# A decoder layer on one core: the products of a weight chunk are taken block by block, wide and narrow matmuls in turn

**Profile.** One profiled execution on the slowest core, in us unless ns is written; L12 is line 12 of the kernel. 1 busy time (PEld: TensorE's weight loads), 2 busy tenths in 40 slices (PEclk: granted clock), 3 DMA queues, 4 the chain that ended last, 5 costly groups with the idle time before them and its releaser, 6 DMA issues.

```text
span 1925.0 us, 28344 instructions
## 1 busy us (share of the span) xinstructions
PE 1894.8 (98%) x10858; PEld 1650.6 (86%) x10858; DVE 1167.1 (61%) x1289; ACT 889.4 (46%) x1125; POOL 86.7 (5%) x59
## 2 busy tenths in 40 slices
PE   6999999999999999999999999999999999999997
PEld 5888888888888888888888888888888888888886
DVE  7665555665555667676565566656556556555665
ACT  4444444444444446344465555444434444434454
POOL 4000000000000000424000000000000000000001
PEclk9999999999999999999999999999999999999999
DMA  7556565555655556444545565655655555655553
GB/s 257 183 188 195 178 194 192 180 196 183 188 190 185 187 164 213 153 159 148 175 132 175 158 192 177 196 194 177 197 187 185 193 185 189 184 188 195 172 176 111
DMA packets 343729, 349.90 MB, mean 182 GB/s; under 512 B 5872, under 2 KB 341872, under 8 KB 343664
## 3 DMA queue, kind: packets, MB, share of 16 engines
q1 hardware_dynamic: 343232, 348.28, 56.4%
q10 hardware_dynamic: 432, 0.69, 0.1%
HBM read 346.85 MB, written 2.10 MB: 181 GB/s over the span
## 4 chain that ended last, share of the span: by engine, by line
PE 96%; DVE 3%; issue 0%; POOL 0%; DMA 0%; ACT 0%; DVEq 0%; ACTq 0%; POOLq 0%
PE psum L1125 62%; PE psum L1130 31%; DVE x_split L737 1%; DVE w_split L723 1%; PE psum L1177 1%; DVE w_split L789 0%; PE psum L1274 0%; PE psum L1313 0%; PE psum L1248 0%; PE psum L1162 0%; DMA param_sb<-in_params 0%; PE psum L1304 0%; PE psum L1275 0%; PE psum L1259 0%; DVE x_res L1077 0%
## 5 line engine op out<-in xcount | busy, mean ns | idle before, releaser
L1125 PE MATMUL psum<-x_split,w_split 128*128 128x512 f32 x3328 | 1038.2, 397 | 15.8 <-DVE w_split L789 15.1
L723 DVE TENSOR_TENSOR w_split<-w_raw,w_split 128x1024 fp32r<-128x1024 f32 (+1 forms) x668 | 784.2, 1215 | 239.8 <-ACT w_split L471 234.4
L471 ACT ACTIVATE w_split<-w_raw 128x1024 fp32r<-128x1024 f32 (+1 forms) x668 | 655.1, 1030 | 339.6 <-PE psum L1130 339.6
L1130 PEld LDWEIGHTS psum<-x_split,w_split 128*128 128x128 f32 x3328 | 612.7, 189 | 139.0
L1130 PE MATMUL psum<-x_split,w_split 128*128 128x256 f32 x3328 | 641.2, 279 | 0.0
L1125 PEld LDWEIGHTS psum<-x_split,w_split 128*128 128x128 f32 x3328 | 516.5, 189 | 26.8 <-issue 10.0
L1125 PE MATMUL psum<-h_split,w_split 128*128 128x512 f32 x1640 | 507.0, 395 | 0.0
L1130 PEld LDWEIGHTS psum<-h_split,w_split 128*128 128x128 f32 x1640 | 300.3, 188 | 67.7
L478 ACT ACTIVATE lo_sum<-psum 128x512 f32<-128x512 f32 x159 | 95.0, 598 | 532.7 <-PE psum L1125 532.7
L1130 PE MATMUL psum<-h_split,w_split 128*128 128x256 f32 x1640 | 314.7, 279 | 0.0
L1125 PEld LDWEIGHTS psum<-h_split,w_split 128*128 128x128 f32 x1640 | 254.1, 189 | 4.9
(11 more groups left out here) (124 smaller groups left out, 585.5 us busy)
## 6 DMA issues: line engine op xcount, KB each, us to landing
w_raw<-in_ffn_up SPq DMA_DIRECT2D x87, 1024.0 KB, 5.1
w_raw<-in_ffn_gate SPq DMA_DIRECT2D x86, 1024.0 KB, 5.1
w_raw<-in_ffn_down SPq DMA_DIRECT2D x64, 1024.0 KB, 5.4
w_raw<-in_w_in SPq DMA_DIRECT2D x48, 1024.0 KB, 5.1
w_raw<-in_ffn_down SPq DMA_DIRECT2D x32, 768.0 KB, 4.8
w_raw<-in_w_out SPq DMA_DIRECT2D x16, 1024.0 KB, 5.4
x_res<-in_x_t SPq DMA_DIRECT2D x8, 256.0 KB, 5.5
w_raw<-in_ffn_gate SPq DMA_DIRECT2D x8, 256.0 KB, 5.7
```

The costliest lines, as they stand in the source:

```text
L471: nc.scalar.activation(w_split[:, slot % 2, 0, h * half:(h + 1) * half], w_raw[:, slot, h * half:(h + 1) * half], ACT.Copy).then_inc(hi_ma ...
L723: nc.vector.tensor_tensor(w_split[:, slot % 2, 1, part], w_raw[:, slot, part], w_split[:, slot % 2, 0, part].bitcast(F32), ALU.subtract).t ...
L1125: return mm(psum[:, 2 * j + b, :], one, other, start=first, stop=last)
L1130: return mm(psum[:, 2 * j + b, 256:512], one, other, start=False, stop=False)
```

**Timings so far.**

| quantity | value |
|---|---|
| median of 3 runs | 1926.78 us (1925.06 to 1931.01) |
| time of the profiled execution | 1926.78 us |
| its span | 1925.0 us, granted clock 0.995 |
| PE busy | 1894.8 us, 98%, 10858 matmuls |
| DVE busy, ACT busy | 1167.1 us (61%), 889.4 us (46%) |
| chain of waits, PE L1125 and L1130 | 62% and 31% |
| matmuls of 512 columns (L1125) | 3328 + 1640 + 256, mean 397, 395 and 405 ns of one |
| matmuls of 256 columns (L1130) | as many, mean 279 ns of one |
| PE's longest waits in all | 15.1 us for DVE w_split L789 (5 times, at the start), 4.6 us for DVE diag L768 |
| the second chunk of the first strip of the last residual phase (6 blocks k) | its matmuls start at 1848.61 us |

**Computes.**

```python
def _swiglu(x, w_gate, w_up, w_down):
    return (jax.nn.silu(x @ w_gate) * (x @ w_up)) @ w_down
...
x = x + 0.5 * _swiglu(_rmsnorm(x, ffn1_norm[l]), ffn1_w_gate[l], ffn1_w_up[l], ffn1_w_down[l])
u = _rmsnorm(x, mix_norm[l]) @ w_in[l]
...
x = x + jnp.concatenate([a_out, b_out], axis=-1) @ w_out[l]
x = x + 0.5 * _swiglu(_rmsnorm(x, ffn2_norm[l]), ffn2_w_gate[l], ffn2_w_up[l], ffn2_w_down[l])
x = _rmsnorm(x, final_norm[l])
```

**Modification.** The chunk and the separate chunk of the last strip become one function, with one helper for the products of a (b, k) pair. Except in the first two chunks of the kernel, the loop now has b outside and k inside, so all of a chunk's products for one bank come before those for the other. Within a pair the order is high then low where the bank is started, and low then high elsewhere; before, both blocks' high products came ahead of both low ones for each k (the reverse for the last k). The waits for the left operand stand at their k of b = 0 as before. The three products of the last strip keep their order.

```diff
--- before.py
+++ after.py
@@ -1082,62 +1082,53 @@
             pe.sem_inc(chunk_used, USED_CREDIT)
             mm = nc.tensor.matmul
 
-            def merged_products(out, first, last, stationary, moving):
-
-                mm(out[:, 0:256], stationary[0], moving[:, 0, :], start=first, stop=False)
-                mm(out[:, 0:256], stationary[1], moving[:, 0, :], start=False, stop=False)
-                return mm(out[:, 0:256], stationary[0], moving[:, 1, :], start=False, stop=last)
-
-            def merged_chunk(c, slot, j, kn, second, left, block_ready, block_done):
-
-                pe.wait_ge(lo_made, lo_value(c))
-                w = w_split[:, slot % 2, :, 0:kn * STRIP].rearrange("p l (k n) -> p l k n", n=STRIP)
-                for b in range(2):
-                    for k in range(kn):
-                        cols = slice(b * P, (b + 1) * P)
-                        if b == 0 and block_ready is not None and block_ready(k) is not None:
-                            pe.wait_ge(*block_ready(k))
-                        ins = merged_products(psum[:, 2 * j + b, :], not second and k == 0, second and k == kn - 1,
-                                              (w[:, 0, k, cols], w[:, 1, k, cols]), left(k))
-                    if block_done is not None and b == 0:
-                        ins.then_inc(block_done, 1)
-                ins.then_inc(chunk_used, 1)
-
-            def chunk(c, slot, j, kn, second, left, block_ready=None, still=False, first_two=False):
+            def hi_lo_products(out, first, last, stationary, moving, moving_hi, merged):
+
+
+                def high():
+                    return mm(out, stationary[0], moving, start=first, stop=last)
+
+                def low():
+                    return mm(out[:, 256:512], stationary[1], moving_hi, start=False, stop=False)
+                if merged:
+                    moving_lo = moving[:, 1, :]
+                    mm(out[:, 0:256], stationary[0], moving_hi, start=first, stop=False)
+                    mm(out[:, 0:256], stationary[1], moving_hi, start=False, stop=False)
+                    return mm(out[:, 0:256], stationary[0], moving_lo, start=False, stop=last)
+                if first:
+                    high()
+                    return low()
+                low()
+                return high()
+
+            def chunk(c, slot, j, kn, second, left, block_ready=None, still=False, first_two=False, merged=False,
+                      block_done=None):
+
+
 
                 if not first_two:
                     pe.wait_ge(lo_made, lo_value(c))
                 w = w_split[:, slot % 2, :, 0:kn * STRIP].rearrange("p l (k n) -> p l k n", n=STRIP)
-                for k in range(kn):
-                    if first_two and k % 4 == 0:
+                for b, k in [(b, k) for k in range(kn) for b in range(2)] if first_two else \
+                        [(b, k) for b in range(2) for k in range(kn)]:
+                    cols = slice(b * P, (b + 1) * P)
+                    if first_two and b == 0 and k % 4 == 0:
                         pe.wait_ge(even_lo, 2 * c + k // 4 + 1)
-                    if first_two and k % 4 == 2:
+                    if first_two and b == 0 and k % 4 == 2:
                         pe.wait_ge(lo_made, lo_value(c) - (k == 2))
-                    if block_ready is not None and block_ready(k) is not None:
+                    if b == 0 and block_ready is not None and block_ready(k) is not None:
                         pe.wait_ge(*block_ready(k))
                     a = left(k)
                     first = not second and k == 0
                     last = second and k == kn - 1
-
-                    def high(b):
-                        cols = slice(b * P, (b + 1) * P)
-                        one, other = (a[:, 0, cols], w[:, :, k, :]) if still else (w[:, 0, k, cols], a)
-                        return mm(psum[:, 2 * j + b, :], one, other, start=first, stop=last)
-
-                    def low(b):
-                        cols = slice(b * P, (b + 1) * P)
-                        one, other = (a[:, 1, cols], w[:, 0, k, :]) if still else (w[:, 1, k, cols], a[:, 0, :])
-                        return mm(psum[:, 2 * j + b, 256:512], one, other, start=False, stop=False)
-                    if last:
-                        low(0)
-                        low(1)
-                        high(0)
-                        ins = high(1)
+                    if still:
+                        ins = hi_lo_products(psum[:, 2 * j + b, :], first, last,
+                                             (a[:, 0, cols], a[:, 1, cols]), w[:, :, k, :], w[:, 0, k, :], False)
                     else:
-                        high(0)
-                        high(1)
-                        low(0)
-                        ins = low(1)
+                        ins = hi_lo_products(psum[:, 2 * j + b, :], first, last,
+                                             (w[:, 0, k, cols], w[:, 1, k, cols]), a, a[:, 0, :], merged)
+                    if block_done is not None and (b, k) == (0, kn - 1):
+                        ins.then_inc(block_done, 1)
                 ins.then_inc(chunk_used, 1)
 
             def x_block(second):
@@ -1222,21 +1213,16 @@
                         very_last = isinstance(s, int) and s == LAST_STRIP
                         pe.wait_ge(psum_freed, s + 1)
                         pe.wait_ge(*ready[0])
-                        if very_last:
-                            merged_chunk(2 * s, 2 * j, j, kn, False, h_block(0), None, None)
-                        else:
-                            chunk(2 * s, 2 * j, j, kn, False, h_block(0))
+                        chunk(2 * s, 2 * j, j, kn, False, h_block(0), merged=very_last)
                         if ph["g0"] is None and isinstance(i, int) and i + j == 0:
                             sb_values(3)
                         if ph["g0"] is not None:
                             pe.wait_ge(hidden_ready, ph["g0"] + kn - 1)
                         else:
                             pe.wait_ge(sb_ready, 3)
-                        last_ready = lambda k: ready[1] if k == kn - 2 else None
-                        if very_last:
-                            merged_chunk(2 * s + 1, 2 * j + 1, j, kn, True, h_block(1), last_ready, last_block)
-                        else:
-                            chunk(2 * s + 1, 2 * j + 1, j, kn, True, h_block(1), block_ready=last_ready)
+                        chunk(2 * s + 1, 2 * j + 1, j, kn, True, h_block(1),
+                              block_ready=lambda k: ready[1] if k == kn - 2 else None,
+                              merged=very_last, block_done=last_block if very_last else None)
                 loop(pe, ph["bodies"], body, first=ph["g0"] is None, last=ph["norm"] == NORM_FINAL, unroll=2)
```

**Outcome.** Slower: a run takes 0.68% more time than it did.

The changed kernel takes 1942.9 us (1942.41 to 1944.48), the kernel before 1928.31 us beside it (1925.06 to 1931.01). The ratio is 1.0068, 95% interval 1.0055 to 1.0082: slower by 0.7%, outside the range of the prediction and on the other side. Eleven further executions of the changed kernel took 1937.67 to 1944.19 us.

A forecast was written before the change was run, and what follows sets the result against it. TensorE, busy 98% of the span, was taken to bound the kernel. About 8 ns less per four matmuls over 2612 blocks, up to 20 us, with waits adding about 0, led from 1926.8 to 1910 us, range 1898 to 1930.

The forecast's parts named there:

- TensorE bounds the kernel, and all of the effect is on the path: Whole kernel: TensorE is busy 98% of the span, so the gain of up to 20 us is all on the path.
- From one start to the next, narrow to narrow takes 0.119 us and narrow to wide 0.112: Inner blocks of ordinary chunks: without narrow to narrow, about 8 ns less per four matmuls, up to 20 us over 2612 blocks.
- The neighbour times are additive: Matmul stream: start-to-start times by neighbour can be summed for the new order; the gain of up to 20 us rests on this.
- The prediction's own escape: Matmul stream: if the short step only follows a pair of narrow ones, nothing changes and the time stays at 1926.8 us.
- Staying in one bank has no price: Matmuls within one PSUM bank: no price expected, as narrow ones back to back there already run at 0.12 us each.
- The waits for the left operand, which block 0 now meets sooner, add about 0: Block 0 meets its input waits up to 2.1 us sooner; all were expected to hold, adding about 0.
- The tightest, for the last hidden strip: Input wait of block 0: strip final at 1849.87, TensorE would ask for it at 1850.01, so it just holds.
- The way to the other side: Alternating widths in one bank costs 2 ns on each of 10400 matmuls, 21 us, giving 1948 us; chance of slower 0.12.

**Why the prediction was wrong.**

The main cause: a stream in which 512-column (wide) and 256-column (narrow) matmuls alternate can run at two paces, 346.7 or 353.3 ns for a pair of one wide and one narrow, and can keep whichever it has for hundreds of microseconds; the old order (two wide, two narrow) runs at 348.3 ns in between. In the changed kernel each output block of a strip's first chunk begins wide, narrow, narrow, wide, and in the FFN phases this leaves 7 of the 32 pairs of a strip at the fast pace and 23 at the slow one. (In the w_out phase the same code has 23 fast and 7 slow, and a strip takes 11.140 us.) A full strip there takes 11.260 us instead of 11.167, and the mean over 500 us of the first FFN is 351.7 ns a pair instead of 348.8. The two FFNs account in this way for 11.9 of the 14.8 us by which the span grew. Another 2.4 us came in the projections and the attention, of which 1.7 us is, as an estimate, TensorE's lower clock for 3.4 us longer in that one execution. Four versions show that it is the order of widths: with widths in turn the kernel takes 1942.9 us in one PSUM bank and 1943.5 us with the bank changing each pair; with widths in twos it takes 1930.6 us in one bank and about 1928.5 us in two. Where in TensorE the two paces come from no trace here shows.

Point by point:

- TensorE bounds the kernel, and all of the effect is on the path: right. PE's longest waits stayed the same (14.8 and 4.6 us against 15.1 and 4.6), and the end moved by what the pairs cost, with the small part of the clock.
- From one start to the next, narrow to narrow takes 0.119 us and narrow to wide 0.112, so an order without narrow to narrow saves 8 ns in four matmuls, 20 us in all: this is the step that failed, first as a reading. (Its own figures give 7 ns and 18 us.) The start of a weight load had been taken for the start of the matmul ahead of it. In the block that was read the three narrow and wide matmuls start at 1079.471, 1079.587 and 1079.700, the weight load at 1079.590: it lags its matmul by 3 ns, which makes one step look 3 ns too long and the next 3 ns too short. Between matmuls themselves the trace before has means of 115.8 ns for narrow to narrow and 116.5 ns for narrow to wide (100 to 600 us). There was no gain to be had from neighbours. The rows had a warning: two narrow matmuls cover 0.39 us where one takes 0.28, so the second starts at 0.11, not at 0.12.
- The neighbour times are additive, so that they can be carried over to another order: this failed too. With the measured means the new order would cost 699 ns for four matmuls, as against 698 before; it costs 693 at the one pace and 707 at the other. A step is not a property of two neighbours: in the slow pace wide to narrow takes 241, 236 and 233 ns in turn, and in the fast pace of a kernel in which every pair runs wide then narrow always 230 (between 100 and 600 us). The prediction's own escape, that nothing changes if the times are not additive, left out that they can end on the worse side.
- Staying in one bank has no price: nearly right. With the old order of widths, in twos, one bank instead of two cost 0.14% (0.03 to 0.25%), and part of that may be its extra places where equal widths meet.
- The waits for the left operand, which block 0 now meets sooner, add about 0: right. None of them appears among the waits of after. The tightest, for the last hidden strip of the second FFN, was forecast to hold by 0.14 us. In the version with every pair wide then narrow, 0.3% faster than the kernel before, it and the same wait in the first FFN missed by some 70 ns each. Behind both stalls the pace was the slow one, in the first FFN for 73 us, and that cost more than the stall.
- The way to the other side, that alternating widths in one bank costs a few ns for each accumulation and gives 1948 us: right in kind and near in size (1942.9), but held to be the unlikely case. Its reason was wrong in two parts: the cost is not tied to the bank, and it is not one of every alternation, which at the fast pace is cheaper than the old order.

The pace as a state that is kept has its strongest proof in one pair. A kernel in which every pair runs wide then narrow takes 1921.4 us, 0.31% less than the kernel before, most of it at 346.7 ns. With a single pair of each FFN reversed it takes 1935.2 us, and in its trace the reversed pair of the second FFN is where 346 becomes 353.3 ns, for 560 us and 9.4 us of time. What stays open is when such a place changes the pace. One more reversed pair in each FFN of the changed kernel was expected to save 13 us, but left the pace as it was (1940.7 us). In the profiled execution of the 1935.2 us version the reversed pair of the first FFN changed nothing either, nor did a stall of 67 ns, at the same wait at which 71 ns went with a switch in the 1921.4 us version.

The Trainium skill, "TensorE: Matmul & The Clock Gate", section "Wait — 56ns, not 53.3ns?", has back-to-back matmuls of N columns start N / 2.4 GHz + about 2.5 ns apart once warm. As an estimate by that page a pair would take 215.8 + 109.2 = 325 ns. The traces do not agree for this stream, in which the operands are fp32r and each matmul has a weight load of its own: a pair takes 346.7 to 353.3 ns at full granted clock. The measurement decides; which of the two makes the difference no run here shows.

**What to carry to other kernels.**

When TensorE is never idle, read its rate over a long stretch (matmuls in 500 us) and as a sequence of starts, and compare starts of one kind of record only: an offset of 3 ns between two kinds, times ten thousand, is larger than the effect. A difference of a few ns between neighbours read from one order does not carry over to another order; measure the new order itself. A regular stream can have more than one steady pace, so a change that looks neutral in columns and instructions can move the time by nearly 1% either way, and one reordered pair, perhaps one short stall, can decide which.

**What the runs showed of the hardware that was not expected.**

- Alternating 512- and 256-column matmuls of fp32r operands at full granted clock: 346.7 or 353.3 ns a pair, kept through loops, chunk waits that cost nothing, and changes of phase, in one kernel for over 600 us; two wide and two narrow: 348.3 ns a pair.
- The slow pace repeats after three pairs, with wide to narrow steps of 241, 236 and 233 ns and narrow to wide steps of 120, 113 and 117 ns.
- One reversed pair switched the pace, and so, as it seems, did a stall of 71 ns, at the same place in both FFNs. The time lost is then not the 71 ns but 6.7 ns for every pair until the next switch.
- Neither is a sure switch: of two reversed pairs in the same execution one switched the pace and one did not, and a stall of 67 ns at the same wait did not.
